# Decoder layer with routed experts: where the first expert tile's rows are formed and read, in what order VectorE works around the routing, and when the ring of expert weights is loaded

**Profiler page.** The page is one execution under the profiler, slowest core; times in us unless marked ns, Lnnn a source line. Parts: engine busy times, 40 slices in busy tenths (PEclk is TensorE's granted clock), DMA queues, the critical chain, the costliest instruction groups (busy, mean ns, idle before and its releaser), DMA issues.

```text
span 498.4 us, 8188 instructions
## 1 busy us (share of the span) xinstructions
PE 476.2 (96%) x3166; PEld 325.7 (65%) x3166; DVE 290.4 (58%) x550; ACT 194.5 (39%) x402; POOL 143.5 (29%) x206
## 2 busy tenths in 40 slices
PE   8999999999999999999999999999689999999993
PEld 4888788787788788768888888888232222223240
DVE  4889877889987877866474851466532321111201
ACT  6644134695777777763234321100012122111120
POOL 1208626559094000000000000000265544553121
PEclk9999999999999999999999999998899999999998
DMA  8570361220222022014457882956699999999932
GB/s 308 80 225 31 76 210 56 84 72 16 83 84 86 2 64 64 7 57 126 120 151 285 276 331 68 395 211 237 244 402 389 366 372 376 373 387 379 330 69 55
DMA packets 62057, 94.06 MB, mean 189 GB/s; under 512 B 13274, under 2 KB 45114, under 8 KB 62018
## 3 DMA queue, kind: packets, MB, share of 16 engines
q1 hardware_dynamic: 53840, 69.31, 40.4%
q10 hardware_dynamic: 4242, 15.75, 7.9%
q0 software_dynamic: 3936, 8.47, 6.8%
HBM read 86.10 MB, written 10.49 MB: 194 GB/s over the span
## 4 chain that ended last, share of the span: by engine, by line
PE 74%; DVE 13%; SPq 4%; ACT 4%; issue 2%; DMA 1%; POOL 0%; POOLq 0%; DVEq 0%; ACTq 0%
PE pj L2277 15%; PE pj L1866 10%; PE pj L1868 10%; PE pj L1867 10%; PE m_both L2314 8%; SPq L590 2%; PE tp L2219 2%; PE pj L2290 1%; DVE split L490 1%; PE m_both L1866 1%; PE m_both L1867 1%; PE sc_both L1867 1%; PE sc_both L1866 1%; PE m_both L1868 1%; PE sc_both L1868 1%
## 5 line engine op out<-in xcount | busy, mean ns | idle before, releaser
L1866 PE MATMUL pj<-h_high,split 128*128 128x512 f32 x192 | 76.7, 400 | 0.0
L1868 PE MATMUL pj<-h_high,split 128*128 128x512 f32 x192 | 74.9, 390 | 0.0
L1867 PE MATMUL pj<-h_low,split 128*128 128x512 f32 x192 | 74.8, 390 | 0.0
L687 POOL TENSOR_TENSOR rstd<-ssq,half_col 128x1 f32<-128x1 f32 x8 | 4.4, 553 | 196.0 <-DVE ssq L1167 183.1
L2277 PE MATMUL pj<-arena_front 128*32 128x512 f32 x408 | 56.2, 610 | 4.5 <-DVE arena_front L1775 4.3
L2277 PE MATMUL pj<-arena_back,arena_front 128*32 128x512 f32 x296 | 50.6, 594 | 1.8 <-ACT arena_front L1051 1.8
L1765 DVE SCALAR_TENSOR_TENSOR arena_back<-pj,rate_all,arena_back 128x256 f32<-128x256 f32 x11 | 5.3, 484 | 79.6 <-ACT arena_back L1079 79.6
L753 POOL DMA_INDIRECT arena_front<-h_rows,idx_quarters x40 | 40.3, 1008 | 19.3 <-issue 11.6
L490 DVE TENSOR_TENSOR split<-arena_front,split 128x2048 fp32r<-128x2048 f32 (+1 forms) x20 | 42.7, 2137 | 5.0 <-ACT split L471 5.0
L1866 PEld LDWEIGHTS pj<-h_high,split 128*128 128x128 f32 x192 | 36.1, 188 | 9.6 <-issue 2.3
L471 ACT ACTIVATE split<-arena_front 128x2048 fp32r<-128x2048 f32 (+1 forms) x20 | 34.8, 1742 | 18.3 <-PE sc_both L1868 10.9
(11 more groups left out here) (337 smaller groups left out, 1020.8 us busy)
## 6 DMA issues: line engine op xcount, KB each, us to landing
arena_front<-in_w_expert_up_dram SPq DMA_DIRECT2D x18, 1024.0 KB, 23.4
arena_back<-in_w_expert_up_dram SPq DMA_DIRECT2D x14, 1024.0 KB, 22.6
arena_front<-in_w_in_dram SPq DMA_DIRECT2D x12, 1024.0 KB, 5.4
arena_back<-in_w_expert_down_dram ACTq DMA_DIRECT2D x11, 1024.0 KB, 12.1
arena_back<-in_w_expert_down_dram SPq DMA_DIRECT2D x5, 1024.0 KB, 8.0
arena_front<-in_w_out_dram SPq DMA_DIRECT2D x4, 1024.0 KB, 6.0
arena_back<-in_x_dram SPq DMA_DIRECT2D x4, 512.0 KB, 6.1
arena_front<-in_w_ssm_glu_gate_dram SPq DMA_DIRECT2D x8, 256.0 KB, 2.7
```

What stands on the lines that cost most here:

```text
L1866: pe.matmul(dst, sh, mh, start=first and i == 0, stop=False)
L1867: pe.matmul(dst, sh, ml, start=False, stop=False)
L1868: ins = pe.matmul(dst, sl, mh, start=False, stop=last and i == len(terms) - 1)
```

**Old kernel.**

- time, median of 3 runs: 499.25 us (498.96 to 500.09)
- the profiled execution: time, its span: 500.29 us, 498.4 us
- busy: TensorE, VectorE, ScalarE, GpSimd: 476.2, 290.4, 194.5, 143.5 us
- chain that ended last, by engine: PE 74%, DVE 13%, SPq 4%, ACT 4%, issue 2%, DMA 1%
- DMA: 94.06 MB, mean 189 GB/s

**Task.**

```python
x = x + merged @ w_out[i]
h2 = rmsnorm(x, norm_ffn[i])
x = x + hierarchical_moe(h2, w_coarse[i], w_fine[i], w_expert_up[i], w_expert_down[i])

def hierarchical_moe(h, w_coarse, w_fine, w_up, w_down):
    coarse = jax.nn.softmax(t @ w_coarse, axis=-1)
    g_prob, g_idx = lax.top_k(coarse, 1)
    fine = (t @ w_fine).reshape(n_tok, N_GROUPS, EXPERTS_PER_GROUP)[arange(n_tok), g_idx]
    top_vals, top_idx = lax.top_k(fine, TOP_K)
    top_w = jax.nn.softmax(top_vals, axis=-1) * g_prob
    gates = sum(one_hot(expert_id, N_EXPERTS) * top_w[..., None], axis=1)
    g_part, u_part = jnp.split(einsum('nd,edf->nef', t, w_up), 2, axis=-1)
    act = silu(g_part) * u_part * gates[..., None]
    return einsum('nef,efd->nd', act, w_down)
```

**Change tried.**

- `first_rows` writes chunks 0 to 3 to the bank of the shares (`mb[0]`) in place of `tp[0]`; its first four products take the place of the two idle products (`spin`), and the rest are put in another order with `count_places` and `place_tokens`.
- ScalarE reads both banks of tile 0's rows; VectorE's read of the second bank is gone.
- On VectorE the shares are worked out ahead of the index list (`read_tokens`), and the gain and variance of the last token tile and the picks of the second batch stand later.
- Ring loads 5 to 12 wait neither for the stores of `h2_rows` nor for the gather of tile 1.

```diff
--- before.py
+++ after.py
@@ -517,6 +517,7 @@
 
 
         idx_bank, share_bank, place_bank = sc[1][:, 2 * P:2 * P + 2 * NE], mb[0][:, 0:2 * 4 * NE], mb[1]
+        first_bank = [mb[0], tp[1]]
         over_bank = place_bank[0:1, TT * NE:TT * NE + 1]
 
         def load_down(eng, n):
@@ -632,12 +633,7 @@
             for n in range(ND):
                 load_down(sp, n)
             piece_used(sp, P_OUT + 2)
-            for t in range(TT):
-                sp.wait_ge(h2_stored[t], 16)
-            for i in range(5, 8):
-                load_half(i)
-            sp.wait_ge(gathered[1], 16)
-            for i in range(8, 13):
+            for i in range(5, 13):
                 load_half(i)
             sp.wait_ge(x2_stored, 16 * TT)
             sp.wait_ge(xt_full, 2)
@@ -1094,10 +1090,11 @@
             act.wait_ge(r_dve, 1)
             act.activation(below, below, ACT.Exp).then_inc(r_act, 1)
             act.wait_ge(small_loaded, 16 * 16)
-            act.wait_ge(xt_full, 1)
-            for k in range(DC // 2):
-                ins = act.activation(xgT[0][:, k, :], tp[0][:, k * P:(k + 1) * P], ACT.Copy, scale=gain_col[:, k:k + 1])
-            ins.then_inc(xt_done[0], 1)
+            for h in range(2):
+                act.wait_ge(xt_full, h + 1)
+                for k in range(DC // 2 * h, DC // 2 * (h + 1)):
+                    ins = act.activation(xgT[0][:, k, :], first_bank[h][:, (k % 4) * P:(k % 4 + 1) * P], ACT.Copy, scale=gain_col[:, k:k + 1])
+                ins.then_inc(xt_done[h], 1)
             for e in range(NT):
                 step(e)
             last_silu(0)
@@ -1697,17 +1694,18 @@
             choose(*BATCHES[1])
             turned2_piece(last, 0)
             row_piece(last, 1)
-            gained(1, TT - 1)
+            v.wait_ge(places_full, 2)
+            first_places(*BATCHES[1])
             turned2_piece(last, 1)
-            variance2(TT - 1)
             read_places(*BATCHES[1], 2)
-            pick_places(*BATCHES[1]).then_inc(pick_done, 1)
-            first_places(*BATCHES[1])
             choose(*BATCHES[2])
             select_first(*BATCHES[1])
+            variance2(TT - 1)
+            gained(1, TT - 1)
             v.wait_ge(places_full, 3)
             first_places(*BATCHES[2])
             select_first(*BATCHES[2])
+            pick_places(*BATCHES[1]).then_inc(pick_done, 1)
             read_places(*BATCHES[2], 3)
             pick_places(*BATCHES[2]).then_inc(pick_done, 1)
             mark(v.tensor_reduce(flag_f[:], place[:].rearrange("p k t -> p (k t)"), AX_X, ALU.max))
@@ -1719,12 +1717,6 @@
             tt(by_tile, by_tile, bc(rstd[:, TT:2 * TT].rearrange("p (t o) -> p t o", o=1), [P, TT, NG + NE]), ALU.mult
                ).then_inc(r_dve, 1)
 
-            v.wait_ge(idx_full, 1)
-            mark(read_tokens())
-            for j in range(SUBS):
-                mark(read_shared_tokens(j))
-            settle()
-            v.sem_inc(first_idx, 1)
             link(tt(rates, choice, bc(rstd[:, TT:2 * TT].rearrange("p (k t o) -> p k t o", k=1, o=1), [P, 2, TT, NE]), ALU.mult))
             link(v.tensor_copy(shares[:, :, :, :, 2], rates))
             mark(tt(shares[:, :, :, :, 3], rates, shares[:, :, :, :, 2].bitcast(F32), ALU.subtract))
@@ -1740,6 +1732,12 @@
             link(tt(counted, choice, bc(kept.rearrange("p t (k e) -> p k t e", k=1), [P, 2, TT, NE]), ALU.mult))
             link(v.tensor_copy(shares[:, :, :, :, 0], counted))
             tt(shares[:, :, :, :, 1], counted, shares[:, :, :, :, 0].bitcast(F32), ALU.subtract).then_inc(shares_done, 1)
+            v.wait_ge(idx_full, 1)
+            mark(read_tokens())
+            for j in range(SUBS):
+                mark(read_shared_tokens(j))
+            settle()
+            v.sem_inc(first_idx, 1)
             of_own = lambda x: x.rearrange("p (g n) -> p g n", g=NG)[:, :, 0:SUBS]
             for lane in range(LANES):
                 for r in range(LANES):
@@ -1770,10 +1768,6 @@
                 v.wait_ge(th_done, NT + n)
                 stt(act_e[1][:, cols], pj[1 - n][:, P:2 * P], rate_all[:, own(NT - 1):own(NT - 1) + 1], th_e[1][:, cols], ALU.mult, ALU.mult).then_inc(act_done, 1)
 
-            v.wait_ge(xt_full, 2)
-            v.wait_ge(small_loaded, 16 * 16)
-            tt(xgT[0][:, DC // 2:, :], tp[1][:].rearrange("p (k n) -> p k n", k=DC // 2),
-               bc(gain_col[:, DC // 2:].rearrange("p (k o) -> p k o", o=1), [P, DC // 2, P]), ALU.mult).then_inc(xt_done[1], 1)
             v.wait_ge(idx_full, 2)
             for q, dst in ((1, rate_all), (0, gate_all)):
                 mark(read_shares(dst, q))
@@ -2193,6 +2187,16 @@
 
                 return pe.matmul(over_bank, flag_f[:], ones[:, 0:1].bitcast(F32), start=True, stop=True, skip_group_check=True)
 
+            def first_rows(t, ks=range(DC)):
+
+                pe.wait_ge(sel_done, t + 1)
+                for k in ks:
+                    of_chunk = x2[:, t, :].rearrange("p (a n b) -> p a b n", n=P, b=2)[:, k // 2, k % 2]
+                    ins = pe.matmul(first_bank[k // 4][:, (k % 4) * P:(k % 4 + 1) * P], of_chunk, sel[:, t, :], start=t == 0 and k % 4 == 0,
+                                    stop=t == TT - 1 and k % 4 == 3, skip_group_check=True)
+                    if t == TT - 1 and k % 4 == 3:
+                        ins.then_inc(xt_full, 1)
+
             u = 2 * TT - 1
             pe.wait_ge(x2_done, 2 * (u - 1))
             out_piece(u, 0, first_k)
@@ -2206,29 +2210,17 @@
             turn_rows2(u, 0)
             out_piece(u, 1, last_k).then_inc(pj_full, 1)
             count_places(*BATCHES[1], 2)
-            spin(sc[1], 2)
+            first_rows(0, first_k)
             turn_rows2(u, 1)
             router(u)
-
-
-            def first_rows(t):
-
-                pe.wait_ge(sel_done, t + 1)
-                for k in range(DC):
-                    of_chunk = x2[:, t, :].rearrange("p (a n b) -> p a b n", n=P, b=2)[:, k // 2, k % 2]
-                    ins = pe.matmul(tp[k // 4][:, (k % 4) * P:(k % 4 + 1) * P], of_chunk, sel[:, t, :], start=t == 0 and k % 4 == 0,
-                                    stop=t == TT - 1 and k % 4 == 3, skip_group_check=True)
-                    if t == TT - 1 and k % 4 == 3:
-                        ins.then_inc(xt_full, 1)
-
-            pe.wait_ge(h2T_done, 2 * 2 * TT)
-            first_rows(0)
+            first_rows(0, last_k)
+            first_rows(1)
             count_places(*BATCHES[2], 3)
-            first_rows(1)
+            pe.wait_ge(pick_done, 1)
+            place_tokens(*BATCHES[0])
             first_rows(2)
-            for n in range(2):
-                pe.wait_ge(pick_done, n + 1)
-                place_tokens(*BATCHES[n])
+            pe.wait_ge(pick_done, 2)
+            place_tokens(*BATCHES[1])
             first_rows(3)
             pe.wait_ge(pick_done, 3)
             place_tokens(*BATCHES[2]).then_inc(idx_full, 1)
```

**Effect.** Change in run time: -0.65%.

The changed kernel takes 497.33 us (median of 13 runs, 496.28 to 498.48); the kernel before, run beside it, takes 500.37 us (498.96 to 503.44). The ratio is 0.9935, with a 95% interval of 0.9917 to 0.9953: faster by 0.65%, some 3 us. That is outside the forecast range and half of the forecast gain. The profiled execution took 497.27 us, its span is 495.4 us.

What follows compares the result with a forecast made beforehand. From the second expert tile TensorE never idles and DMA is full, so time is tile 1's start (367.07 us) plus a fixed rest, if weights keep up. Sum: 499.25 - 5.7 - 1.0 + 0.5 = 493.0 us, range 490.8 to 496.4.

Steps and rivals of the forecast that it cites:

- the price of the gather: Tile 1's gather, running beside eight megabytes of ring loads, takes 1.5 to 2 times as long, lands near 358 us: 0.5 us charged.
- The way to a slower kernel that I had named: Unheld loads delay last row store, then gather, by some 10 us; tile 1 begins near 369, about 501 us; slower: chance 0.05.
- The removal: Ahead of tile 1: tile 0's pause and slow second half go, 5.7 us, plus 1 us in front; 6.7 us at most.
- the front: Ahead of tile 0's halves: half of the first 3.21 us of row products replaces idle ones, order tightens; 1 us.
- The weights: Ring loads gain DMA time left idle, so weights stay ahead of a TensorE six microseconds earlier; no term in the sum.
- The reorderings: Ahead of tile 0's halves: row products in place of idle ones and a tighter order gain 1 us.

**Why the prediction was right in its direction and wrong in its size.**

**The main cause of the measured time.** The change takes about 8 us out of the path ahead of the second expert tile (tile 1) and gives back about 5 us in a new wait for that tile's gathered rows, whose gather takes 9.0 us beside the unheld weight loads in place of 4.2. The products of the shares, right behind the first expert tile, began at 355.33 us in place of 363.46: 8.1 us. Tile 1's first products then stood 8.0 us behind them in place of 3.6, and its first five groups of four records (half a chunk each) took 2.69 us in place of 2.17: 4.9 us back, 3.2 us left; the span fell by 3.0 us. In those 8.0 us TensorE waited 5.24 us for the gather; the 1.75 us for which it waited there for ScalarE before are gone, and the turn of the rows took 1.97 us in place of 1.13. When the gather alone was left out of the changed kernel, it took 492.13 us, 0.9833 of the kernel before in place of 0.9935: the missing 5 us are that wait and the lower clock behind it.

**The step that failed is the price of the gather.** The forecast charged 0.5 us for it; it cost 4.9. The forecast let the gather be issued 1 us earlier than before, take 1.5 to 2 times the 4.6 us that it had read for before (the trace shows 4.2), and land near 358 us. That is the lower edge only: twice the time gives 360.3 us, over 3 us after the 357 at which it had TensorE want the rows, and the sum had no room for it. The gather landed near 361.4 us. Of these 3.4 us, some 2.1 are its length, 9.0 us, near the forecast's upper edge, and 1.3 its issue: 352.47 us, later than before by 0.3 us and not earlier by 1. The index list was read 1.2 us earlier, as forecast, but the gather also waits for the store of the last rows. I had named that store as what the loads might delay, and put it at nothing in the sum; that the diff itself moves the gain which feeds it, behind the choices of the last tile, I had passed over. It was issued at 343.64 in place of 339.39 us, and took 7.7 us to land in place of 3.1, so it landed after the list was read. With the gain alone put back in its old place on VectorE the gather was issued at 350.92 us, and the wait fell from 5.24 to 3.75 us. The way to a slower kernel that I had named, a store and then a gather delayed by the loads, is thus what happened, at half its price: the gather landed some 5 us later and not 10, and tile 1 began at 363.37 us and not near 369.

**A lower clock belongs to that price.** TensorE's granted clock was 0.79 from 357 to 364 us, a stretch that holds most of the wait of 5.24 us and the work behind it. Tile 1's first four records took 0.86 us where such a group takes 0.43: the lower of the two levels, 1.2 GHz in place of 2.4. The turn and the first five groups took 1.4 us longer than before. With the gain put back the wait was shorter, but in the trace the slow groups lasted until 366.05 us, which gave the 1.5 us back. That trace is of the longest of five runs, and the ratio (0.9913, 0.9887 to 0.994) leaves it open whether the earlier store gains the 1 us by which the ratio lies below the changed kernel's. The forecast had no term for a clock that falls in the new wait.

**The removal was larger than forecast.** I counted 4.28 + 1.43 us for the pause between the halves of the first expert tile and its slow second half, and 1 us for the front. It came to 8.1 us. The excess of 1.4 us is about what the profiled execution of before lost to a lower clock ahead of the first expert tile (the third number from the end is the granted clock):

```profile
337.00:343.00 6.00, 5.40 (x33) 4.67 (x32) 5.36 (x30) 0.72 (x2) 0.55 (x1) 0.82 0.44 172
343.00:350.00 7.00, 7.00 (x58) 7.00 (x57) 1.98 (x11) 0.94 (x4) 0.00 (x0) 0.91 0.94 342
```

From the counting of the second batch of tokens to the first expert tile it took 12.9 us (337.62 to 350.52). With the loads unheld alone, which changes nothing in TensorE's order there, the clock was 1.00 in both stretches and it took 11.4 us (337.35 to 348.73).

**The weights: right, and far more than a footnote.** The forecast said that the ring of up weights gains the DMA time left idle and that the weights stay ahead. They did: no wait for weights in the changed kernel, and none in the kernel without the gather, where TensorE is earlier still. But I set this beside the sum, where it was the condition of the whole gain. With the two holds put back the changed kernel took 508.54 us (1.0164), and ScalarE's reads alone on the kernel before, with the loads held, took 505.69 us (1.0106): TensorE ran 6 to 7 us ahead, stopped twice for up weights near 450 and 460 us, 8 us in all, and then ran part of the time at the lower clock (0.69 and 0.53 behind the two waits with the holds put back). With the holds put back the DMA share was 0.02, 0.66, 1.02 and 0.65 in the four stretches from 337 to 364 us, against 0.74, 0.99, 1.03 and 1.03 in the changed kernel. By these shares, an estimate, the DMA engines stood idle some 9 us longer there, close to the 7.8 us of the two waits. Unheld loads alone gave 0.9997, since the old pause hid the slower gather. Only both together gain: ScalarE's reads with unheld loads gave 0.9891 (0.9858 to 0.9924) without any of the reorderings.

**The reorderings.** I credited the one-hot products in place of idle ones and the tighter order with 1 us. From the counting of the second batch to the shares the changed kernel takes 17.6 us (337.75 to 355.33), and the kernel with ScalarE's reads and unheld loads alone 18.4 us (337.15 to 355.56), so the reorderings do win 0.8 us there. But the gather is issued 2.3 us later (352.47 in place of 350.17), and the time is no better. Whether they cost time in all stays open: the two intervals overlap.

**Why the gather is slower.** It took 4.2 and 4.6 us in the two traces with five of the loads held up to its landing and the last store early, 7.9 us with three loads started 4.5 us ahead of it, and 8.6 to 9.1 us in the three with all of them unheld. The DMA share from 350 to 357 us rose from 0.47 to 1.03. The plainest pair is ScalarE's reads with the loads held and unheld, with nothing else changed: 4.6 and 8.6 us. That the loads cause it is shown by these runs; how the engines divide their time between queues is not. On that, the Trainium skill, "DMA: Bandwidth & Descriptors", section "Queues, rings and completion order", says that each DMA engine goes round the queues that have work and changes only after a whole packet. The traces agree in kind: in the changed kernel the store landed at 351.3 us, 7.7 us after its issue and not 3.1, while weight loads issued before it, from 339.64 us on, took 17 us and more to land, so it was neither put first nor kept to their end. By that rule an even split between two queues would give twice the time, an estimate; the gather came to 2.1 times (9.0 against 4.2), the store to 2.5 to 3.0 times (7.7 to 9.4 against 3.1).

**What to carry to other kernels.**

Where the last engine never idles and the transfers are saturated as well, making the engine earlier needs the transfers to be earlier too: look for the hold that feeds them, and take both away or neither. Before a hold on bulk loads is dropped, list every short transfer on the critical path that will run beside them, with all that each waits for, and price it at the length that a saturated stretch shows. A wait that moves from one releaser to another may also bring a lower clock behind it; in one trace here that took back all of a wait shorter by 1.5 us.

**What the runs showed of the hardware.**

A store of 512 KB, with nothing beside it or little, landed in 2.7 to 3.2 us, and in 7.7 to 9.4 us beside streaming loads of 1 MB. A gather of tile 1's rows took 4.2 to 4.6 us without these loads and 8.6 to 9.1 us beside them. After idle times of 2.32 to 5.24 us ahead of tile 1 the turn of its rows took 1.97 us in place of 1.13, and how long the lower clock lasted did not follow the length of the wait. The products came back to full pace 3.3 us after the turn began in the kernel with both parts alone (358.77 to 362.09) and in the changed kernel (361.47 to 364.77), where the waits were 2.32 and 5.24 us. They came back after 6.1 us with the early store (359.98 to 366.05) and after 6.2 us with the loads held again (359.11 to 365.27), where the waits were 3.75 and 2.55 us.
